# Five places of split weights, each at its own byte offset

## The chip, the cores and the metric

The kernel runs on one core of one Trainium2 chip. Its time is the device time of one execution in microseconds (us); the span of a profiled execution is the time from its first to its last instruction. Engines are named as in the profile: PE is TensorE's matmul, PEld its weight load, DVE VectorE, ACT ScalarE, POOL GpSimd, SP the engine that issues most transfers.

## The reference, cut to what matters

Two decoder layers on 256 tokens of width 1024, all in float32:

```
for l in range(2):
    z = rms_norm(x) @ w_in[l]                       # 1024 x 5632
    A = s5_branch(...); B = diff_attention(...)     # mixers on slices of z
    m = sigmoid(g_ssm) * (A @ w_proj_ssm[l]) + sigmoid(g_attn) * (B @ w_proj_attn[l])
    x = x + m @ w_out[l]
    h = rms_norm(x)
    x = x + (swiglu(h) if l == 0 else top-2-of-8 expert swiglu(h))   # inner width 2816
return rms_norm(x)
```

Nearly all of the work is the product of activations with weights that are read once from memory.

## The kernel before, in words

**Slots.** All large weights come as one stream of slots of 1 MiB, 128 partitions by 2048 float32 values (8192 bytes in a partition). There are eleven segments of 33 slots: segment 0 is the mixer of layer 0, segment 1 the dense feed-forward, segment 2 the mixer of layer 1, and then eight rounds, one for each expert.

**Split.** A product in full float32 is built from three products of rounded values. For each slot SP loads the raw weights (`load`, L660), ACT copies them rounded to fp32r (`act_split`, L599: "w_hi"), and DVE subtracts that from the raw slot (`dve_split`, L605: "w_lo"). `mm3` (L1936 to L1940) then issues three matmuls with the rounded parts of both operands: high by high on L1938, low activation by high weight or the reverse on L1939 and L1940.

**Roles.** A matmul has a stationary operand, which a weight load brings into the array, and a moving operand, which streams through it. In the gate and up slots of segment 1, and in three slots of each mixer (slots 1, 2 and 20), the weights are stationary (128x128) and 256 columns of activations move. In all other slots the activations are stationary and 512 columns of weights move: 24 such matmuls in a mixer slot or a down slot of segment 1, 12 in a slot of a round.

**Places.** The split weights of a slot lie in a place. `split_of` (L562) says which: three places lie one behind the other in the tiles `w_hi` and `w_lo`, and the rounds have two more, `w_hi_more0/1` and `w_lo_more0/1` (L343, L344), cut from areas that the mixers use before. Segments 0 to 2 go through the three places in turn (`i % NW`), rounds through five and at their end four (`ROUND_POS`). The number p that is counted is turned into a place by `(p + 2) % NW`: p = 0 is the third place of the tile, p = 1 the first, p = 2 the second.

**Addresses.** The areas of the activations, the raw slots and the places are laid out so that they begin at the same byte address modulo 512 (L233, L284), and the pieces that a matmul reads lie multiples of 512 bytes further on. So both operands of a matmul begin at the same residue. The one exception is `LEAD` (L47): the gate and up slots of segment 1 that are not in the first place begin 48 values, 192 bytes, later (`stationary`, L556). Slot 1 of segment 1 is in the first place and has no offset. The small tiles behind `w_lo`, the identity used by transposes among them, follow at whatever address comes next.

**Order.** The order of the work on every engine is written out by hand. ACT and DVE split two slots ahead in segments 0 to 2 and three ahead in a round. A split waits until the last matmul has read the place that it fills; a load waits until DVE has read the raw slot that it overwrites.

Of the kernel before, what the change touches and what calls it, by code (L numbers as in the profile page):

```python
# [9 lines left out]
F32R = mybir.dt.float32r  # L10
# [7 lines left out]
P = 128  # L18
# [25 lines left out]
SLOT = 2048  # L44
SEG = 33
NRAW, NW, AHEAD = 4, 3, 2
LEAD = 48  # L47
RAW_POS = [i % 4 if i < 24 else (i - 24) % 3 for i in range(SEG)]
RAW_USES = [RAW_POS.count(p) for p in range(NRAW)]
GROUP_BLOCK = 512  # L50
# [46 lines left out]
FFN_SLOTS = [("g", 0), ("u", 0)]  # L97
# [101 lines left out]
def trunk(nc, t):  # L199
    ctx = ExitStack()  # L200
    with ctx:
        here = [(nc.sbuf_base + 63) // 64 * 64]

        def at(name, shape, dt, addr):
            return nc.alloc_sbuf_tensor_at(name, list(shape), dt, offset=addr)

        def size(shape, dt):
            n = 2 if dt == BF16 else 4
            for s in shape[1:]:
                n *= s  # L210
            return (n + 31) // 32 * 32

        def sb(name, shape, dt=F32):
            a = here[0]
            here[0] += size(shape, dt)
            return at(name, shape, dt, a)

        def room(nbytes):
            a = here[0]
            here[0] += nbytes  # L220
            return a
# [7 lines left out]
        hTh = at("hT_hi", [P, KD, SEQ], F32R, a_hT)  # L229
        hTl = at("hT_lo", [P, KD, SEQ], F32R, a_hT + 8192)  # L230
        raw = sb("w_raw", [P, NRAW, SLOT])
        wh = sb("w_hi", [P, NW * SLOT + LEAD], F32R)
        here[0] += (a_hT - here[0]) % 512  # L233
        wl = sb("w_lo", [P, NW * SLOT + LEAD], F32R)
        ident = sb("ident", [P, P])
        identb = sb("identb", [P, P], BF16)
        maskb = sb("maskb", [P, P], BF16)
# [46 lines left out]
        here[0] += (a_hT - here[0]) % 512  # L284
        a_q, a_k, a_v = room(8192), room(8192), room(8192)
        a_u, a_yh, a_yl = room(4096), room(4096), room(4096)
        a_tab = room(32768)
        a_rr = room(16384)
        a_att = room(6144)
        qT = at("qT", [P, HEADS, SEQ], F32, a_q)  # L290
        kT = at("kT", [P, HEADS, SEQ], F32, a_k)
# [48 lines left out]
        bTh = at("eactT_hi", [P, 2, 4, P], F32R, a_hT)  # L340
        bTl = at("eactT_lo", [P, 2, 4, P], F32R, a_hT + 4096)
        rawx = at("w_raw_more", [P, 1, SLOT], F32, a_tab + 8192)
        whx = [at("w_hi_more0", [P, 1, SLOT], F32R, a_rr), at("w_hi_more1", [P, 1, SLOT], F32R, a_tab + 16384)]  # L343
        wlx = [at("w_lo_more0", [P, 1, SLOT], F32R, a_rr + 8192), at("w_lo_more1", [P, 1, SLOT], F32R, a_tab + 24576)]  # L344
        ysh = at("y_slots_hi", [P, D], F32R, a_yh)
        ysl = at("y_slots_lo", [P, D], F32R, a_yl)
        yrow = at("y_slots", [P, D], F32, a_yh)
# [205 lines left out]
            p = (RAW_POS if seg < 3 else ROUND_POS)[i]  # L553
            return raw[:, p, :] if p < NRAW else rawx[:, 0, :]

        def stationary(seg, i):  # L556

            if seg == 1:
                return i % NW != 1 and FFN_SLOTS[i][0] != "d"
            return False  # L560

        def split_of(seg, i):  # L562

            p = i % NW if seg < 3 else ROUND_POS[i]
            if p < NW:
                a = (p + 2) % NW * SLOT + (LEAD if stationary(seg, i) else 0)
                return wh[:, a:a + SLOT], wl[:, a:a + SLOT]
            return whx[p - NW][:, 0, :], wlx[p - NW][:, 0, :]

# [9 lines left out]
        def act_split(act, seg, i, r=None, ahead=False):  # L579

            s, val = landed(seg, i, r)
            act.wait_ge(s, val + 16 * ROUND_USES[ROUND_POS[i]] if ahead else val)

            if seg == 3 and (r is not PROLOGUE):
                back = before_in(ROUND_POS, i)
                if ahead:
                    s, val = used(3, back + SEG, r)
                elif back >= 0:
                    s, val = used(3, back, r)
                else:  # L590
                    s, val = used(3, back + SEG, r)
                    val = val - (NB if s is s_gu else USED_ROUND)
                act.wait_ge(s, val)
            elif seg == 3 or i < NW:
                if seg:
                    act.wait_ge(*used(seg - 1, i - NW + SEG))
            else:
                act.wait_ge(*used(seg, i - NW))
            nc.scalar.activation(split_of(seg, i)[0], raw_of(seg, i), ACT.Copy).then_inc(s_hi, 1)  # L599

        def dve_split(dve, seg, i, r=None, ahead=False):

            dve.wait_ge(s_hi, nslot(seg, i + (SEG + 1 if ahead else 1), r))
            h, l_ = split_of(seg, i)
            nc.vector.tensor_tensor(l_, raw_of(seg, i), h.bitcast(F32), ALU.subtract).then_inc(s_lo, 1)  # L605
# [8 lines left out]
        def parts(seg, i, k):  # L614
            return [a.rearrange("p (k n) -> p k n", k=k) for a in split_of(seg, i)]
# [1875 lines left out]
```

## Time and profile before

| what | us |
|---|---|
| median of 2 runs (lowest, highest) | 1452.74 (1451.63, 1453.85) |
| span of the profiled execution | 1453.1 |
| PE busy / PEld busy | 1426.3 / 1202.9 |
| DVE busy / ACT busy / POOL busy | 1179.7 / 884.7 / 141.4 |

The granted clock of TensorE over the span is 0.994 of full speed. The profiled execution took 1453.1 us from its first to its last instruction, which lies between the two timed runs. PE busy counts a matmul from its start to a modelled end, and matmuls overlap in the pipeline, so the distance from one start to the next, not the duration, is what a matmul costs.

### The profile page before, as it was taken

Reading aid. Unit: us, or ns where it says so; the run is one execution under the profiler, and the core shown is the slowest. Engines: PE = TensorE matmul, PEld = TensorE weight load, DVE = VectorE, ACT = ScalarE, POOL = GpSimd, SP = SyncE. Lnnn points to the kernel's source line nnn. Section 1 sums busy time; section 2 is a strip of 40 time slices with the busy share of each in tenths; the row PEclk is TensorE's granted clock in tenths of the full one; section 3 lists DMA queues with packets and bytes.
Section 4 is the critical chain, followed back from the end, with each engine's and each line's share of the span. In section 5 each row is a group of like instructions: output and inputs, shape, how many; then the busy total and the mean of one; then the engine's idle time right before and its main releaser. Section 6 shows DMA issues by size and latency. Waiting matters only on the chain.

```text
span 1453.1 us, 22261 instructions
## 1 busy us (share of the span) xinstructions
PE 1426.3 (98%) x8381; PEld 1202.9 (83%) x8381; DVE 1179.7 (81%) x1181; ACT 884.7 (61%) x879; POOL 141.4 (10%) x195
## 2 busy tenths in 40 slices
PE   8999999999999999999999999999999999999997
PEld 6887888999998888887888888888888888888875
DVE  7998886676467697876988988889898898898896
ACT  5334754534344345644768768777777777777774
POOL 1910100000000000101960000000000000000100
PEclk9999999999999999999999999999999999999999
DMA  7443445776455442454999999999999999999993
GB/s 285 136 180 121 156 159 189 261 246 233 151 189 192 174 160 97 151 188 161 365 413 390 406 363 399 380 364 413 353 398 394 354 404 370 379 397 347 419 376 145
DMA packets 94247, 408.87 MB, mean 281 GB/s; under 512 B 28769, under 2 KB 43233, under 8 KB 47714
## 3 DMA queue, kind: packets, MB, share of 16 engines
q1 hardware_dynamic: 75984, 391.37, 69.9%
q10 hardware_dynamic: 17042, 12.36, 2.6%
q0 software_dynamic: 1152, 4.19, 0.7%
q8 instruction: 46, 0.75, 0.2%
q14 instruction: 23, 0.19, 0.0%
HBM read 390.98 MB, written 14.16 MB: 279 GB/s over the span
## 4 chain that ended last, share of the span: by engine, by line
PE 78%; DVE 11%; DMA 3%; SPq 3%; issue 2%; ACT 2%; POOL 1%; DVEq 0%; POOLq 0%; ACTq 0%
PE psum L1938 25%; PE psum L1940 24%; PE psum L1939 24%; DVE w_lo L605 4%; SPq L696 3%; PE psum L1954 2%; DMA w_raw<-in_stream 2%; DMA x_normed<-y_rows,row_number 1%; ACT w_hi L599 1%; ACT square_out L993 0%; PE psum L2284 0%; PE psum L2005 0%; DVE s_r L1511 0%; ACT prob L1129 0%; PE psum L1987 0%
## 5 line engine op out<-in xcount | busy, mean ns | idle before, releaser
L605 DVE TENSOR_TENSOR w_lo<-w_raw,w_hi 128x2048 fp32r<-128x2048 f32 x267 | 607.9, 2293 | 130.2 <-ACT w_hi L599 129.4
L599 ACT ACTIVATE w_hi<-w_raw 128x2048 fp32r<-128x2048 f32 x267 | 509.4, 1915 | 251.1 <-PE psum L1940 191.5
L1938 PE MATMUL psum<-w_hi,hsT_hi 128*128 128x512 f32 x448 | 176.0, 393 | 0.8 <-DVE hsT_lo L1829 0.8
L1940 PE MATMUL psum<-w_lo,hsT_hi 128*128 128x512 f32 x448 | 174.5, 390 | 0.0
L1939 PE MATMUL psum<-w_hi,hsT_lo 128*128 128x512 f32 x448 | 174.3, 389 | 0.0
L1938 PE MATMUL psum<-w_hi,hT_hi 128*128 128x512 f32 x376 | 152.7, 406 | 1.8 <-ACT gate_ssm L1075 1.4
L605 DVE TENSOR_TENSOR w_lo_more<-w_raw,w_hi_more 128x2048 fp32r<-128x2048 f32 x56 | 128.2, 2289 | 24.3 <-ACT w_hi_more L599 23.6
L1940 PE MATMUL psum<-w_lo,hT_hi 128*128 128x512 f32 x376 | 147.4, 392 | 0.0
L1939 PE MATMUL psum<-w_hi,hT_lo 128*128 128x512 f32 x376 | 147.1, 391 | 0.0
L599 ACT ACTIVATE w_hi_more<-w_raw 128x2048 fp32r<-128x2048 f32 x56 | 107.1, 1913 | 21.6 <-DMA w_raw<-in_stream 12.4
L1938 PE MATMUL psum<-hT_hi,w_hi 128*128 128x256 f32 x416 | 116.6, 280 | 0.2 <-DVE hT_lo L1463 0.2
L1940 PE MATMUL psum<-hT_lo,w_hi 128*128 128x256 f32 x416 | 116.5, 280 | 0.0
L1939 PE MATMUL psum<-hT_hi,w_lo 128*128 128x256 f32 x416 | 116.3, 280 | 0.0
L1938 PE MATMUL psum<-w_hi_more,hsT_hi 128*128 128x512 f32 x256 | 101.2, 395 | 0.0
L1940 PE MATMUL psum<-w_lo_more,hsT_hi 128*128 128x512 f32 x256 | 99.8, 390 | 0.0
L1939 PE MATMUL psum<-w_hi_more,hsT_lo 128*128 128x512 f32 x256 | 99.6, 389 | 0.0
L1938 PEld LDWEIGHTS psum<-w_hi,hsT_hi 128*128 128x128 f32 x448 | 84.1, 188 | 17.8 <-DVE w_lo L605 1.0
L1940 PEld LDWEIGHTS psum<-w_lo,hsT_hi 128*128 128x128 f32 x448 | 84.1, 188 | 17.8
L1939 PEld LDWEIGHTS psum<-w_hi,hsT_lo 128*128 128x128 f32 x448 | 84.2, 188 | 17.0
L605 DVE TENSOR_TENSOR w_lo_more<-w_raw_more,w_hi_more 128x2048 fp32r<-128x2048 f32 x40 | 91.4, 2285 | 1.2 <-ACT w_hi_more L599 1.2
L1938 PE MATMUL psum<-w_hi,eactT_hi 128*128 128x512 f32 x224 | 89.7, 401 | 1.6 <-DVE eactT_lo L1871 1.6
L1940 PE MATMUL psum<-w_lo,eactT_hi 128*128 128x512 f32 x224 | 87.4, 390 | 0.0
(429 smaller groups left out, 2651.2 us busy)
## 6 DMA issues: line engine op xcount, KB each, us to landing
w_raw<-in_stream SPq DMA_DIRECT2D x323, 1024.0 KB, 6.9
w_raw_more<-in_stream SPq DMA_DIRECT2D x40, 1024.0 KB, 7.7
h_rows<-one_row ACTq DMA_DIRECT2D x10, 512.0 KB, 6.6
round_rows<-h_rows SPq DMA_DIRECT2D x7, 512.0 KB, 7.0
y_rows<-y_slots ACTq DMA_DIRECT2D x7, 512.0 KB, 9.2
y_rows<-one_row ACTq DMA_DIRECT2D x4, 512.0 KB, 6.2
gain_row<-in_gain_rows SPq DMA_DIRECT2D x3, 512.0 KB
x_tok<-in_x SPq DMA_DIRECT2D x2, 512.0 KB, 6.2
```

The source lines that it names most:

```text
L599: nc.scalar.activation(split_of(seg, i)[0], raw_of(seg, i), ACT.Copy).then_inc(s_hi, 1)
L605: nc.vector.tensor_tensor(l_, raw_of(seg, i), h.bitcast(F32), ALU.subtract).then_inc(s_lo, 1)
L696: sp.dma_start(zT[rows(g, q), j, :, :], quad(U4, g, j, q)).then_inc(s_zt, 16)
L1938: mm(out, lh, rh, start=start, stop=False)
L1939: mm(out, ll, rh, start=False, stop=False)
L1940: return mm(out, lh, rl, start=False, stop=stop)
L1954: i = nc.tensor.transpose(dst[:, k * P:(k + 1) * P], s, ident[:, :])
```

## The change

The single offset of 48 values goes, and with it the function `stationary`. Each of the five places gets a fixed offset of its own, in every segment and in both roles of the weights: 4, 8 and 16 values (16, 32, 64 bytes) for the three places in the tiles, 32 and 64 values (128, 256 bytes) for the two more places of the rounds. The two areas from which these are cut grow by 512 bytes each, and the tiles behind `w_lo` move down by 128 bytes.

```
-LEAD = 48
+LEADS = (4, 8, 16, 32, 64)
...
-        wh = sb("w_hi", [P, NW * SLOT + LEAD], F32R)
+        wh = sb("w_hi", [P, NW * SLOT + LEADS[NW - 1]], F32R)
         here[0] += (a_hT - here[0]) % 512
-        wl = sb("w_lo", [P, NW * SLOT + LEAD], F32R)
+        wl = sb("w_lo", [P, NW * SLOT + LEADS[NW - 1]], F32R)
...
-        a_tab = room(32768)
-        a_rr = room(16384)
+        lead3, lead4 = 4 * LEADS[NW], 4 * LEADS[NW + 1]
+        a_tab = room(32768 + (lead4 + 511) // 512 * 512)
+        a_rr = room(16384 + (lead3 + 511) // 512 * 512)
...
-        whx = [at("w_hi_more0", [P, 1, SLOT], F32R, a_rr), at("w_hi_more1", [P, 1, SLOT], F32R, a_tab + 16384)]
-        wlx = [at("w_lo_more0", [P, 1, SLOT], F32R, a_rr + 8192), at("w_lo_more1", [P, 1, SLOT], F32R, a_tab + 24576)]
+        whx = [at("w_hi_more0", [P, 1, SLOT], F32R, a_rr + lead3), at("w_hi_more1", [P, 1, SLOT], F32R, a_tab + 16384 + lead4)]
+        wlx = [at("w_lo_more0", [P, 1, SLOT], F32R, a_rr + 8192 + lead3), at("w_lo_more1", [P, 1, SLOT], F32R, a_tab + 24576 + lead4)]
...
-        def stationary(seg, i):
-
-            if seg == 1:
-                return i % NW != 1 and FFN_SLOTS[i][0] != "d"
-            return False
-
         def split_of(seg, i):
 
             p = i % NW if seg < 3 else ROUND_POS[i]
             if p < NW:
-                a = (p + 2) % NW * SLOT + (LEAD if stationary(seg, i) else 0)
+                a = (p + 2) % NW * SLOT + LEADS[(p + 2) % NW]
                 return wh[:, a:a + SLOT], wl[:, a:a + SLOT]
             return whx[p - NW][:, 0, :], wlx[p - NW][:, 0, :]
```

## Rows read from the trace of the kernel before

**Rows 1.** The chain that ended last, by line: feed-forward, then six of the rounds.

```profile
by line: PE psum L1938 32.0%; PE psum L1940 31.7%; PE psum L1939 31.5%; PE psum L1987 2.4%; PE psum L1980 2.1%; PE psum L1990 0.5%
by line: PE psum L1940 31.9%; PE psum L1938 31.9%; PE psum L1939 31.8%; PE psum L1954 2.6%; DMA w_raw<-in_stream 1.7%; PE psum L2284 0.9%; DVE w_lo L605 0.4%; ACT w_hi L599 0.3%; issue 0.1%; SPq L660 0.0%; ACT hsT_hi L1195 0.0%
```

**Rows 2.** Stretches: busy PE, PEld, DVE, ACT, POOL; PE clock, DMA share, GB/s.

```profile
255.00:447.00 192.00, 192.00 (x1563) 180.25 (x1562) 114.61 (x112) 77.11 (x61) 0.00 (x0) 0.98 0.63 212
692.56:785.98 93.42, 93.42 (x427) 77.39 (x427) 83.35 (x49) 71.31 (x49) 54.67 (x67) 1.00 1.00 396
879.28:972.58 93.30, 93.30 (x428) 77.29 (x426) 82.14 (x48) 69.70 (x49) 0.00 (x0) 1.00 0.96 383
```

**Rows 3.** Longest of PE's waits, all rounds: us in total, times, longest.

```profile
PE psum L1938 <- DVE eactT_lo L1871: 1.6, 2, 0.8
```

**Rows 4.** PE in order of time, a round's first seven slots: first and last of 84.

```profile
879.28 0.39 PE L1938 MATMUL psum<-w_hi,hsT_hi 128*128 128x512 f32 x1
...
898.09 0.39 PE L1940 MATMUL psum<-w_lo,hsT_hi 128*128 128x512 f32 x1
```

**Rows 5.** PE in order of time, slot 1 of segment 1 (no offset): first, last of 48.

```profile
260.45 0.28 PE L1938 MATMUL psum<-hT_hi,w_hi 128*128 128x256 f32 x1
...
266.08 0.28 PE L1940 MATMUL psum<-hT_lo,w_hi 128*128 128x256 f32 x1
```

**Rows 6.** The same for slot 2 of segment 2 (no offset): first, last of 48.

```profile
466.89 0.28 PE L1938 MATMUL psum<-hT_hi,w_hi 128*128 128x256 f32 x1
...
472.53 0.28 PE L1940 MATMUL psum<-hT_lo,w_hi 128*128 128x256 f32 x1
```

**Rows 7.** The same for slot 5 of segment 1 (192 bytes): first, last of 48.

```profile
282.55 0.28 PE L1938 MATMUL psum<-hT_hi,w_hi 128*128 128x256 f32 x1
...
288.09 0.28 PE L1940 MATMUL psum<-hT_lo,w_hi 128*128 128x256 f32 x1
```

**Rows 8.** The same for slots 2 and 3 of segment 1 (192 bytes): first, last of 96.

```profile
266.21 0.28 PE L1938 MATMUL psum<-hT_hi,w_hi 128*128 128x256 f32 x1
...
276.97 0.28 PE L1940 MATMUL psum<-hT_lo,w_hi 128*128 128x256 f32 x1
```

**Rows 9.** One line's durations (min/median/max ns) in those four kinds of slots, in turn.

```profile
L1939 PEld LDWEIGHTS psum<-hT_hi,w_lo x15: 188/192/192, 260.8 to 265.8; 128*128 128x128 f32 x15
L1939 PE MATMUL psum<-hT_hi,w_lo x15: 281/283/283, 260.9 to 266.0; 128*128 128x256 f32 x15
...
L1939 PE MATMUL psum<-hT_hi,w_lo x33: 276/276/283, 266.0 to 276.9; 128*128 128x256 f32 x33
...
L1939 PE MATMUL psum<-hT_hi,w_lo x16: 279/279/279, 282.7 to 288.0; 128*128 128x256 f32 x16
...
L1939 PEld LDWEIGHTS psum<-w_hi_more,hsT_lo x4: 187/187/187, 901.5 to 903.6; 128*128 128x128 f32 x4
L1939 PE MATMUL psum<-w_hi_more,hsT_lo x4: 389/389/389, 901.8 to 903.8; 128*128 128x512 f32 x4
```

**Rows 10.** PE in order of time, layer 0's mixer, ten steps behind a stall.

```profile
140.51 0.40 PE L1939 MATMUL psum<-w_hi,hT_lo 128*128 128x512 f32 x1
140.74 0.40 PE L1940 MATMUL psum<-w_lo,hT_hi 128*128 128x512 f32 x1
...
142.82 0.39 PE L1940 MATMUL psum<-w_lo,hT_hi 128*128 128x512 f32 x1
```

**Rows 11.** Groups by line, segment 1 alone: busy us, mean ns, idle before.

```profile
L1938 PE MATMUL psum<-hT_hi,w_hi 128*128 128x256 f32 x352 | 98.4, 280 | 0.2 <-DVE hT_lo L1463 0.2
L605 DVE TENSOR_TENSOR w_lo<-w_raw,w_hi 128x2048 fp32r<-128x2048 f32 x33 | 75.5, 2291 | 71.3 <-ACT w_hi L599 71.3
```

**Rows 12.** Costliest groups of the whole span: the splits.

```profile
L605 DVE TENSOR_TENSOR w_lo<-w_raw,w_hi 128x2048 fp32r<-128x2048 f32 x267 | 607.9, 2293 | 130.2 <-ACT w_hi L599 129.4
```

**Rows 13.** The chain by line in layer 0's and layer 1's mixer.

```profile
by line: DVE w_lo L605 17.7%; PE psum L1938 8.7%; SPq L696 8.3%; PE psum L1940 8.3%; PE psum L1939 8.3%; issue 4.7%; DMA w_raw<-in_stream 3.7%; DVE s_r L1511 2.2%; PE psum L1954 1.9%; ACT w_hi L599 1.7%; DVE rope_a L1487 1.5%; DVE rope_c L1
by line: PE psum L1938 23.1%; PE psum L1940 22.1%; PE psum L1939 22.1%; SPq L696 8.3%; PE psum L1954 4.3%; issue 2.3%; PE psum L2050 1.8%; DVE w_lo L605 1.6%; PE psum L2005 1.5%; PE psum L2066 1.2%; PE psum L2067 0.9%; DVE zT_by_lag L1677 0
```

## The prediction

> **What bounds the kernel.** I read the chain that ended last first, stretch by stretch. In the feed-forward of layer 0 and in the rounds some 95% of it is the three matmul lines of `mm3` [rows 1]; PE is busy through each of these stretches, the clock is at 2.4 GHz but for moments (1.00 and 0.98) [rows 2], and PE's longest wait over all eight rounds, 1.6 us in total, is nothing [rows 3]. A round takes 93.3 us because its matmuls take that long, so there a nanosecond off a matmul is a nanosecond off the end. The mixers differ: matmul lines hold 25% of layer 0's chain and 67% of layer 1's [rows 13], (0.253 x 232 + 0.673 x 233) = 215 us out of 361 us of such matmuls there (1440 steps of 226.6 and 288 of 120 ns, by the code's counts and the steps below), so I count a saving in a mixer at 0.6.
>
> Next the distance between matmul starts. In a round 83 steps take 18.81 us, 226.6 ns each, over all five places [rows 4]. 512 columns at 2.4 GHz are 213.3 ns, so 13.3 ns of each matmul is something else. With 256 columns (106.7 ns) and no offset the step is 120.0 ns (5.64 us in 47) [rows 6] and the like in slot 1 of segment 1 [rows 5]: again 13.3 ns too much. With 192 bytes of offset it is 117.9 ns (5.54 in 47) [rows 7], and in one stretch, the two offset slots that follow the slot without offset, 113.3 ns (10.76 in 95) [rows 8]. The durations agree: 283, 279 and 276 ns for the same matmul [rows 9]. So the step has several steady values between 6.6 and 13.3 ns over the columns, the offset is one thing that moves it, and what ran before is another.
>
> **What is removed, added, moved.** No instruction, wait or transfer is added or taken away on any queue. What changes are addresses.
>
> *512 moving columns, weights moving.* No row shows this role with an offset, so it is bounded. Upper bound of the gain: the best step that 256 columns have, 6.7 ns less [rows 6, 8]. The middle: what 192 bytes give in the steady case, 2.1 ns [rows 6, 7]. Zero: for it speaks that a weight load lasts 192 ns where 256 columns run without offset and 187 ns beside 512 columns, as if nothing stood in its way [rows 9]. A loss is possible too: behind a stall the 512-column step is 231.0 ns for ten steps (2.31 us), 4.4 ns more than in the steady state at the same addresses [rows 10]. I take 2.1 ns for the places with 64, 128 and 256 bytes, because the 13.3 ns is the same excess as that of 256 columns without offset, and 192 is a multiple of 64; for 16 and 32 bytes I take the nearest row, no offset, so nothing.
>
> Rounds: 33 slots of 12 matmuls. By `ROUND_POS` 7 slots lie in the third tile place (64 bytes), 7 and 5 in the two further places, 14 in the first two. 19 x 12 x 8 = 1824 matmuls x 2.1 ns = 3.8 us off. Mixers: 11 slots of 24 matmuls in the third place, two mixers, 528 x 2.1 x 0.6 = 0.7 us off. The down slots of segment 1 (16 bytes but for the last, 32) and the other mixer slots: 0.
>
> *256 moving columns, weights stationary.* In segment 1, 22 slots of 48 matmuls (3 x 352) [rows 11] have 192 bytes now, slot 1 excepted. The up slots go to 64 bytes and keep 117.9 by the same choice; the gate slots but the first go to 32 bytes and by the nearest row back to 120.0: 480 x 2.1 = 1.0 us lost. The two slots at 113.3 have that from their neighbours; I let them go as well: 48 x 4.6 more in each, 0.4 us. Bounds: 0 if 32 bytes do as well as 192; the six slots of the mixers with this role (16 and 32 bytes, now none) stay as they are.
>
> *Splits.* ACT and DVE write at the new offsets. In segment 1, where two thirds of the slots carry 192 bytes, a DVE split takes 2291 ns, against 2293 over all slots of these places [rows 11, 12]: an offset costs DVE nothing. For one of 16 bytes no row stands; the cover is large, DVE is busy for 82.1 us of a round of 93.3 [rows 2], and its 33 splits (75.6 us) would have to slow by 15% before DVE set the pace. *Identity and small tiles* move by 128 bytes; some 30 of a round's 426 matmuls use the identity, and at 2.1 ns either way that is below 0.6 us in all. *Transfers* are not touched, but a faster PE asks for slots sooner: 383 GB/s now, and the first round runs at 396 with a DMA share of 1.00 [rows 2], so a round can't go under 93.3 x 383 / 396 = 90.2 us. The 0.5 us a round that I forecast fits in that.
>
> Sum: -3.8 - 0.7 + 1.4 = -3.1 us against the profiled 1453.1, which stands 0.4 above the median of the runs: 1452.7 - 3.1 = **1449.6 us**.
>
> A rule speaks against the change. By the Trainium skill (TensorE: Matmul & The Clock Gate, step by step) PE has two independent read ports, one for the moving operand and one for the weight load, and loading the next weights takes no bandwidth from the running matmul. By that no offset could matter, and the time would stay at 1452.7. The trace disagrees at least in part: 120.0 and 117.9 ns for the same instructions with another start address.
>
> **Rivals.**
> *The moving role takes no notice* (0.27). The 226.6 ns would belong to 512 fp32r columns. For: the undisturbed weight load [rows 9], and a step that is the same in all five places [rows 4]. Against: the equal excess of 13.3 ns. Then only segment 1 moves, 0 to +1.4 us: 1452.7 to 1454.1. The skill's rule would give the lower end of this.
> *All offsets work alike* (0.22). Then all 3168 matmuls of the rounds gain 2.1 ns (6.7 us), the 264 of the down slots 0.6, the mixers' 1440 x 2.1 x 0.6 = 1.8, and segment 1 loses nothing: 1443.7. With the best step everywhere (0.04) it is 6.7 ns: 21.2 + 1.8 + 5.8, and 912 x 4.6 = 4.2 in segment 1: 1420, a round then at 90.6, just above what transfers allow.
> *Near offsets put the two reads in each other's way* (0.15), the side on which it gets slower. At 16 and 32 bytes the step could settle where it is now only behind stalls, 4.4 ns higher [rows 10]: 14 x 12 x 8 = 1344 matmuls in rounds 5.9 us, down slots 1.2, mixers 912 x 4.4 x 0.6 = 2.4, gates 1.4: +10.9, 1463.6; with the gains of the other places 1459. It decides against my forecast from 1.8 ns on at those places. 2% would take 13.5 ns, twice the whole excess of now.
> That the change does nothing it says is not a rival: the pieces that a matmul reads lie multiples of 512 bytes apart, so an offset of a place reaches each of its matmuls.
>
> **How the numbers follow.** My forecast has 0.29: its own range is 1446 to 1452. With the cases above that leaves 0.03 for something unseen. The range of 8 in 10 takes in no effect, all offsets alike with somewhat more than 2.1 ns, and the milder slow case: 1436 to 1461. 2%, about what a measurement of this kernel tells from no change, is 29 us: faster by that only in the best case, 0.04; slower 0.02; within 0.94.
>
> **What would show it.** The step in a round, place by place: 224.5 ns where the offset is 64 bytes or more and 226.6 at 16 and 32; 120.0 in the gate slots of segment 1 and 117.9 in the up slots; a round of 92.8 us; DVE splits at 2.29 us as before. Wrong I am if the places in a round do not differ, if a step lies over 228 ns, or if PE begins to wait for splits.

## The result and the profile after

| | us |
|---|---|
| before, median of 2 runs | 1452.74 |
| changed, median of 2 runs (lowest, highest) | 1465.97 (1465.80, 1466.13) |
| ratio of changed to before, 95% interval | 1.0089 (1.0060 to 1.0119) |
| span of the profiled execution | 1464.0 |

The changed kernel is 0.9% slower. The forecast was 1449.6 us, 3.1 us faster, with a range of 1436 to 1461: the kernel moved the other way, and by more than the range allows.

The head of the changed kernel's page, its busy times (share of the span) and the costliest group of splits:

```profile
span 1464.0 us, 22261 instructions
PE 1440.2 (98%) x8381; PEld 1200.0 (82%) x8381; DVE 1180.4 (81%) x1181; ACT 885.2 (60%) x879; POOL 139.2 (10%) x195
L600 DVE TENSOR_TENSOR w_lo<-w_raw,w_hi 128x2048 fp32r<-128x2048 f32 x267 | 608.3, 2293 | 132.8 <-ACT w_hi L594 131.5
```

There are as many matmuls as before and PE is busy for 13.9 us more. A split takes DVE 2293 ns, as before [rows 12]: the writes at new offsets cost nothing. PE's only wait over all rounds, and the chain by line in six of them:

```profile
PE psum L1933 <- DVE hsT_lo L1824: 0.8, 1, 0.8
...
by line: PE psum L1933 32.2%; PE psum L1935 32.2%; PE psum L1934 32.1%; PE psum L1949 2.5%; PE psum L2279 0.9%
```

The matmul lines still set the pace [rows 1, 3] (L1933 to L1935 are the former L1938 to L1940), so the time is in the steps from one matmul start to the next. Two stretches, segment 1 and a round, columns as in [rows 2]:

```profile
255.36:451.67 196.31, 195.82 (x1609) 182.70 (x1609) 121.05 (x123) 80.98 (x70) 1.41 (x4) 1.00 0.64 219
882.50:977.42 94.92, 94.92 (x427) 77.31 (x426) 82.05 (x48) 69.91 (x49) 0.00 (x0) 1.00 0.95 376
```

A round takes 94.9 us where it took 93.3. Each stretch from the first matmul of its segment to the first of the next, worked out from the two traces:

| stretch, us | before | changed | difference |
|---|---|---|---|
| up to the first such matmul | 20.7 | 20.5 | -0.2 |
| mixer of layer 0 | 234.0 | 234.8 | +0.8 |
| segment 1 | 199.0 | 196.3 | -2.7 |
| mixer of layer 1 | 238.8 | 240.9 | +2.0 |
| seven rounds | 653.2 | 664.6 | +11.4 |
| last round and end | 107.3 | 106.9 | -0.4 |

The sum is +10.9 us, 1464.0 against 1453.1. Two of these rows hold something that is not the change. In segment 1 the profiled execution of the kernel before ran for 6.8 us at the 1.2 GHz level of TensorE's clock: behind slot 21 come small matmuls of 64x16, and from within these to the tenth matmul of slot 22 the granted clock was half, where the changed kernel kept 2.4 GHz. The same stretch, before and changed (the clock is the third number from the end):

```profile
385.05:391.85 6.80, 6.80 (x52) 5.17 (x50) 2.18 (x2) 0.38 (x1) 0.00 (x0) 0.51 0.08 10
385.05:391.85 6.80, 6.80 (x88) 5.58 (x85) 2.89 (x2) 0.87 (x2) 0.00 (x0) 1.00 0.10 13
```

Step by step against step by step in the two traces, that stretch is 3.1 us of the -2.7; the other steps of segment 1 grew by 0.5 us (down slots +1.1, gate slots +0.4, up slots -0.9). In the last round the kernel before waits twice for the split activations, 1.6 us in all [rows 3], and the changed kernel does not; its steps grew there as in the other rounds. So by steps the change costs 13.1 us in the eight rounds and 0.5 in segment 1, and with the 2.8 us by which the mixers grew 16.4; the medians of the runs, two of each kernel, differ by 13.2.

Five neighbouring slots of one round show the step of each place: PE in order of time, first and last of the 12 matmuls of each slot, 11 steps.

```profile
882.50 0.39 PE L1933 MATMUL psum<-w_hi,hsT_hi 128*128 128x512 f32 x1
885.01 0.39 PE L1935 MATMUL psum<-w_lo,hsT_hi 128*128 128x512 f32 x1
885.24 0.40 PE L1933 MATMUL psum<-w_hi,hsT_hi 128*128 128x512 f32 x1
887.79 0.39 PE L1935 MATMUL psum<-w_lo,hsT_hi 128*128 128x512 f32 x1
888.02 0.39 PE L1933 MATMUL psum<-w_hi,hsT_hi 128*128 128x512 f32 x1
890.57 0.40 PE L1935 MATMUL psum<-w_lo,hsT_hi 128*128 128x512 f32 x1
890.80 0.39 PE L1933 MATMUL psum<-w_hi_more,hsT_hi 128*128 128x512 f32 x1
893.37 0.40 PE L1935 MATMUL psum<-w_lo_more,hsT_hi 128*128 128x512 f32 x1
893.60 0.39 PE L1933 MATMUL psum<-w_hi_more,hsT_hi 128*128 128x512 f32 x1
896.12 0.39 PE L1935 MATMUL psum<-w_lo_more,hsT_hi 128*128 128x512 f32 x1
```

64 bytes: 2.51 / 11 = 228 ns; 16: 2.55, 232; 32: 2.55, 232; 128: 2.57, 234; 256: 2.52, 229. Before it was 226.6 in every place [rows 4]. Over all rounds (steps under 250 ns, from the trace) the means are 230.1, 231.8, 232.6, 233.0 and 228.8 ns, against 227.0 to 227.5 before. Times 84 matmuls a round for each of the first four and 60 for the fifth, the differences are 0.22 + 0.40 + 0.44 + 0.50 + 0.08 = 1.64 us, the whole growth of a round (1.63 us). At its nanosecond times each place repeats a cycle of its own: at 16 bytes 235, 235, 230, 227; at 128 bytes 229, 238; at 256 bytes five or so slower steps behind the change of place and then 227, 227, 226 as before the change.

### The profile page after: what moved, and what is told of

Same layout as the page of the kernel before. It is cut to its first block, busy times and chain, and to the rows that moved or that the text cites. A ratio compares the mean times of both kernels' runs of the same rounds, so it can differ in the third digit from the quotient of the medians.

```text
span 1464.0 us, 22261 instructions
## 1 busy us (share of the span) xinstructions
PE 1440.2 (98%) x8381; PEld 1200.0 (82%) x8381; DVE 1180.4 (81%) x1181; ACT 885.2 (60%) x879; POOL 139.2 (10%) x195
## 4 chain that ended last, share of the span: by engine, by line
PE 93%; DVE 4%; ACT 1%; issue 1%; POOL 0%; DMA 0%; DVEq 0%; POOLq 0%; SPq 0%; ACTq 0%
PE psum L1933 29%; PE psum L1935 28%; PE psum L1934 28%; PE psum L1949 3%; DVE w_lo L600 1%; PE psum L2000 1%; PE psum L1975 1%; PE psum L1982 1%; PE psum L2045 1%; ACT square_out L988 0%; PE psum L2279 0%; DMA x_tok<-in_x 0%; ACT prob L1124 0%; PE psum L2061 0%; PE psum L2005 0%
## 5 line engine op out<-in xcount | busy, mean ns | idle before, releaser
L600 DVE TENSOR_TENSOR w_lo<-w_raw,w_hi 128x2048 fp32r<-128x2048 f32 x267 | 608.3, 2293 | 132.8 <-ACT w_hi L594 131.5
L1933 PE MATMUL psum<-w_hi,hsT_hi 128*128 128x512 f32 x448 | 178.0, 397 | 0.8 <-DVE hsT_lo L1824 0.8
L1935 PE MATMUL psum<-w_lo,hsT_hi 128*128 128x512 f32 x448 | 176.5, 394 | 0.0
L1933 PE MATMUL psum<-w_hi,hT_hi 128*128 128x512 f32 x376 | 153.5, 408 | 0.9 <-DVE hT_lo L1458 0.5
L1935 PE MATMUL psum<-w_lo,hT_hi 128*128 128x512 f32 x376 | 148.5, 395 | 0.0
L1933 PE MATMUL psum<-hT_hi,w_hi 128*128 128x256 f32 x416 | 116.8, 281 | 0.2 <-DVE hT_lo L1458 0.2
L1935 PE MATMUL psum<-hT_lo,w_hi 128*128 128x256 f32 x416 | 116.4, 280 | 0.0
L1933 PE MATMUL psum<-w_hi_more,hsT_hi 128*128 128x512 f32 x256 | 102.0, 398 | 0.0
L1935 PE MATMUL psum<-w_lo_more,hsT_hi 128*128 128x512 f32 x256 | 100.6, 393 | 0.0
L1935 PEld LDWEIGHTS psum<-w_lo,hsT_hi 128*128 128x128 f32 x448 | 84.1, 188 | 19.8
L1933 PEld LDWEIGHTS psum<-w_hi,hsT_hi 128*128 128x128 f32 x448 | 84.2, 188 | 19.3 <-DVE w_lo L600 1.0
L1933 PE MATMUL psum<-w_hi,eactT_hi 128*128 128x512 f32 x224 | 90.3, 403 | 0.1
L1935 PE MATMUL psum<-w_lo,eactT_hi 128*128 128x512 f32 x224 | 88.2, 394 | 0.0
```

Source lines behind the costliest of these rows:

```text
L1933: mm(out, lh, rh, start=start, stop=False)
L1935: return mm(out, lh, rl, start=False, stop=stop)
```

## The experiments

From these cycles came theory R: the step is set by the difference of the two operands' start addresses, modulo 256 bytes. Its rivals: W, the offset writes of ACT and DVE disturb PE's reads; and S, it is the change of offset from slot to slot that unsettles the step. Each ratio below is to runs of the kernel before made beside that run, with medians of 1452.3 to 1453.4 us.

**e1_zero: no offset anywhere.** The changed kernel with

```
-LEADS = (4, 8, 16, 32, 64)
+LEADS = (0, 0, 0, 0, 0)
```

> All five offsets are 0, so both operands of every mm3 matmul begin at the same residue, in segment 1 too. Theory R (the step between matmul starts is set by the difference of the two operands' start addresses, modulo 256 bytes, in the changed kernel 226.7 ns at 0 and at 256 bytes, 229.0 at 64, 231.7 at 16, 233.3 at 32, 233.5 at 128): 512-column steps back at 226.7, a round at 93.3 us; only the gate and up slots of segment 1 lose against the kernel before, 117.9 to 120.0 ns on about 1000 matmuls: +2 to +3 us, 1455 to 1456. Theory W (the splits' writes at offset addresses disturb PE's reads): the same here, since no write has an offset. Theory S (slots with different offsets one behind the other unsettle the step, the offset itself does not): the same here.

Measured 1456.01 us, ratio 1.0022 (1.0013 to 1.0032) to before. The 512-column steps are back at 226.7 ns. Slot 6 of segment 1, first and last of 48 matmuls:

```profile
289.08 0.28 PE L1933 MATMUL psum<-hT_hi,w_hi 128*128 128x256 f32 x1
294.72 0.28 PE L1935 MATMUL psum<-hT_lo,w_hi 128*128 128x256 f32 x1
```

5.64 / 47 = 120.0 ns: by the steps the old 192 bytes were worth 2.6 us in segment 1, as all three theories have it (the stretch itself, 198.5 us, is no longer than the 199.0 of before, in which the 3.1 us at the lower clock lie). The loss of the rounds comes from the offsets.

**e2_all128: one offset for all places**, `LEADS = (32, 32, 32, 32, 32)`.

> All five offsets are 128 bytes. R: every 512-column step settles at 233.5 ns, whatever ran before: rounds 396 x 6.8 ns = 2.7 us longer than 93.3, 96.0; down slots +1.8, mixers +5.9, so about 1480 us, slower than the changed kernel. S: one common offset unsettles nothing, 226.7 ns again, 1452 to 1455. W: slower than the kernel before, about as the changed kernel, 1460 to 1470, and no reason for a fixed cycle of steps.

Measured 1476.05 us, ratio 1.0163 (1.0146 to 1.0180). The first seven slots of a round, first and last of 84:

```profile
888.97 0.39 PE L1933 MATMUL psum<-w_hi,hsT_hi 128*128 128x512 f32 x1
908.26 0.40 PE L1935 MATMUL psum<-w_lo,hsT_hi 128*128 128x512 f32 x1
```

19.29 / 83 = 232.4 ns with no change of offset in them. S falls as the main cause. R had 1480: beside 229, 238 there is a second cycle of nine steps with nearly the same mean, and the mixers give less than I counted.

**e4_both128: both operands shifted.** As e2_all128, and

```
-        hsh = at("hsT_hi", [P, KD, P], F32R, a_k)
-        hsl = at("hsT_lo", [P, KD, P], F32R, a_k + 4096)
+        hsh = at("hsT_hi", [P, KD, P], F32R, a_k + 128)
+        hsl = at("hsT_lo", [P, KD, P], F32R, a_k + 4096 + 128)
...
+        (bTh, bTl (eactT) the same, 128 bytes further in a_hT; a_k grows by 512 bytes, a_tab by none)
```

> As the kernel with 128 bytes everywhere, but the stationary activations of the rounds (hsT, eactT, high and low) begin 128 bytes later too, so that in the rounds both operands have the same residue again, at another address; the mixers and segment 1 keep the difference of 128 bytes. R: rounds back at 93.3 us and 226.7 ns, mixers and down slots as with 128 bytes everywhere: about 1460 us. W: the splits write at the same offset addresses as with 128 bytes everywhere, so the rounds stay as slow as there (96 us under R's reading). S: no difference between the two kernels.

Measured 1460.05 us, ratio 1.0050 (1.0033 to 1.0067). The same 84 matmuls:

```profile
886.53 0.39 PE L1933 MATMUL psum<-w_hi,hsT_hi 128*128 128x512 f32 x1
905.35 0.39 PE L1935 MATMUL psum<-w_lo,hsT_hi 128*128 128x512 f32 x1
```

18.82 / 83 = 226.7 ns, while every split writes at the same residue as in e2_all128. W falls. Nor is it the address of one operand by itself: the weights begin 128 bytes late here as in e2_all128, where the step was 232.4, and the activations begin in e2_all128 at the residue that they have in the kernel before, where it was 226.6 [rows 4]. It is the difference of the two operands that counts. This is the run that decides.

**e3_sweep: five more offsets**, `LEADS = (24, 40, 60, 48, 56)`: 96, 160, 240 bytes in the tiles, 192 and 224 in the further places.

> Offsets of 96, 160 and 240 bytes for the three places in the tiles, 192 and 224 for the two more of the rounds: to read the 512-column step at five further offsets. R: each place has a cycle of steps of its own, all between 226.7 and about 234 ns, none as low as 226.7 unless an offset happens to suit; about 1462 to 1475 us. S and W: every place about alike, since each is an offset that differs from its neighbours', 229 to 232 ns.

One run, 1478.86 us, above R's range. Mean steps in the rounds 233.7 (96 bytes), 233.8 (160), 232.9 (240), 232.9 (192), 232.7 (224): all slow in the mean, as R has it, though their cycles differ. At 240 bytes the mean hides several. Slot 0 and slot 10 of one round, the same place (first and last of 12; then the first and the tenth):

```profile
891.49 0.40 PE L1933 MATMUL psum<-w_hi,hsT_hi 128*128 128x512 f32 x1
894.09 0.40 PE L1935 MATMUL psum<-w_lo,hsT_hi 128*128 128x512 f32 x1
...
919.96 0.40 PE L1933 MATMUL psum<-w_hi,hsT_hi 128*128 128x512 f32 x1
922.01 0.39 PE L1933 MATMUL psum<-w_hi,hsT_hi 128*128 128x512 f32 x1
```

2.60 / 11 = 236 ns and 2.05 / 9 = 228 ns at the same difference of addresses (slot 10 reads other pieces of the activations, 2048 bytes on), and slot 10 settles at 226.7, which R did not have. Slot 20, whose operands are at the very addresses of slot 0, takes 233.4 by the trace. So the difference does not fix the step alone.

**e5_fine: offsets within 16 bytes**, `LEADS = (1, 2, 3, 128, 8)`.

> Offsets of 4, 8 and 12 bytes for the three places in the tiles, 512 and 32 for the two more of the rounds: how fine the step sees the difference, and whether 512 is 0 again. R with a grain of 16 bytes: the three tile places stay at 226.7 ns as without an offset, 512 bytes at 226.7, 32 bytes at 233.3 as in the changed kernel. R without a grain: already 4 to 12 bytes change the cycle of steps, to some value between 227 and 235. A theory in which the step depends on the place's tile and not on its offset would give 32 bytes in the fifth place the 227 ns that 256 had there.

One run, 1469.90 us. The slot with 4 bytes and the one with 512, first and last of 12 each:

```profile
887.33 0.40 PE L1933 MATMUL psum<-w_hi,hsT_hi 128*128 128x512 f32 x1
889.93 0.40 PE L1935 MATMUL psum<-w_lo,hsT_hi 128*128 128x512 f32 x1
892.96 0.39 PE L1933 MATMUL psum<-w_hi_more,hsT_hi 128*128 128x512 f32 x1
895.47 0.39 PE L1935 MATMUL psum<-w_lo_more,hsT_hi 128*128 128x512 f32 x1
```

4 bytes, one value, give 2.60 / 11 = 236 ns, as slow as any offset tried; 8 bytes 233.5 and 12 bytes 229.0 in the mean. There is no grain of 16 bytes. 512 bytes behave as 256 did (227 once settled), and 32 bytes give 233.4 in the fifth place, near the 232.6 of the second place in the changed kernel: it is not the place.

**e6_all256: 256 bytes everywhere**, `LEADS = (64, 64, 64, 64, 64)`.

> All five offsets are 256 bytes. R with a period of 256 bytes: as with no offset anywhere, 226.7 ns with 512 columns and 120.0 ns with 256, 1455 to 1457 us. If the period is 512 or more, and the 227 ns that the fifth place kept in the changed kernel was chance, the steps have another cycle, up to 234 ns: up to 1476 us.

Measured 1455.93 us, ratio 1.0021 (1.0010 to 1.0032), the same as e1_zero, with steps of 226.7 and 120.0 ns. 256 bytes are no offset.

**e7_further: one part alone**, `LEADS = (0, 0, 0, 32, 64)`.

> One part of the change alone: 128 and 256 bytes for the two further places of the rounds, none for the three in the tiles. R: the mixers as before; segment 1 without its 192 bytes +2.5 us; in a round the 84 steps at 128 bytes cost 6.5 ns more each (0.55 us), and the slots behind a change of offset some 20 ns each (6 or so changes, 0.1 us): 8 x 0.65 = 5.2 us, so 1460 to 1461. S: half of the changes of offset from slot to slot are still there, so about half of the loss of the changed kernel in a round, 0.8 us, spread over all places.

Measured 1459.23 us, ratio 1.0044 (1.0032 to 1.0056). Slot 2 (no offset) and slot 3 (128 bytes) of a round:

```profile
887.61 0.39 PE L1933 MATMUL psum<-w_hi,hsT_hi 128*128 128x512 f32 x1
890.10 0.39 PE L1935 MATMUL psum<-w_lo,hsT_hi 128*128 128x512 f32 x1
890.33 0.40 PE L1933 MATMUL psum<-w_hi_more,hsT_hi 128*128 128x512 f32 x1
892.89 0.39 PE L1935 MATMUL psum<-w_lo_more,hsT_hi 128*128 128x512 f32 x1
```

226 and 233 ns: only the slots with 128 bytes are slow all through. A change of offset costs a few steps (slots at 256 bytes mean 229.0 ns, the settled step is 226.7); that share of S is real and small.

**e8_third: does history choose the step?** The kernel before with

```
-                return i % NW != 1 and FFN_SLOTS[i][0] != "d"
+                return i % NW == 0
```

> The kernel before, but in segment 1 only the third place keeps its 192 bytes (up slots and the first gate slot); the gate slots have none. To test whether the step has several steady values for one pair of addresses, chosen by what ran before. History: gate slots 120.0 ns, up slots behind them 113.3 as the one such pair in the kernel before, so segment 1 about 1 us shorter: 480 x (120.0 - 117.7) - 528 x (117.7 - 113.3) = -1.2 us; 1452. No history (192 bytes is 117.7 ns): up slots 117.7, +1.1 us, 1454 to 1455. The mixers and rounds as before.

Measured 1451.89 us, ratio 0.9987 (0.9976 to 0.9999). Gate slot 5 (no offset) and up slot 6 (192 bytes) of segment 1, first and last of 48 each:

```profile
283.20 0.28 PE L1938 MATMUL psum<-hT_hi,w_hi 128*128 128x256 f32 x1
288.83 0.28 PE L1940 MATMUL psum<-hT_lo,w_hi 128*128 128x256 f32 x1
288.95 0.28 PE L1938 MATMUL psum<-hT_hi,w_hi 128*128 128x256 f32 x1
294.28 0.28 PE L1940 MATMUL psum<-hT_lo,w_hi 128*128 128x256 f32 x1
```

5.63 / 47 = 119.8 and 5.33 / 47 = 113.4 ns. The up slots have the addresses of before, where slot 6 followed a gate slot at 117.9 [rows 7] and took 5.54 / 47 = 117.9 itself:

```profile
288.20 0.28 PE L1938 MATMUL psum<-hT_hi,w_hi 128*128 128x256 f32 x1
293.74 0.28 PE L1940 MATMUL psum<-hT_lo,w_hi 128*128 128x256 f32 x1
```

Behind a slot at 120.0 they run at 113.3, each time. History is shown. The writes of the splits do not explain it: in the kernel before, slots 3 and 6 both run while a gate slot with 192 bytes is being split, and take 113.3 [rows 8] and 117.9.

**e9_best: more such pairs.** The kernel before with places 33 x 256 bytes apart and

```
+PITCH = SLOT + 64
...
-                return i % NW != 1 and FFN_SLOTS[i][0] != "d"
-            return False
+                return i == 1 or FFN_SLOTS[i][0] == "u"
+            return i in (2, 20)
```

> Weights that move have no offset; weights that stand have 192 bytes only in a slot that directly follows a stationary slot without one: up slots of segment 1, slot 2 of each mixer, and slot 20 of each mixer, which stands alone. The tile places lie 8448 bytes apart (33 x 256), so that any slot may have its offset. R with history: 113.3 ns in all eleven up slots and in slot 2 of the mixers, 117.7 in slot 20, 120.0 in the gate slots and slot 1; rounds and down slots at 226.7. Against the kernel before: about 528 x 4.4 - 480 x 2.3 = -1.2 us in segment 1 and up to 0.8 us in the mixers: 1451 where the kernel before has 1453. Without history (192 bytes is 117.7 ns): 1454.

Measured 1453.00 us, ratio 1.0003 (0.9994 to 1.0012): missed. The up slots of segment 1 run at 113.3 ns, and by steps it is 0.9 us shorter than before, but the rounds are 93.55 us, 0.25 longer, 2.0 us over the eight. In each of them two slots without offset settle elsewhere, slot 2 and slot 20. Slot 2 and then slot 12, which has the same addresses, first and last of 12 each (L1939 to L1941 are `mm3` here):

```profile
882.34 0.39 PE L1939 MATMUL psum<-w_hi,hsT_hi 128*128 128x512 f32 x1
884.90 0.39 PE L1941 MATMUL psum<-w_lo,hsT_hi 128*128 128x512 f32 x1
...
910.13 0.39 PE L1939 MATMUL psum<-w_hi,hsT_hi 128*128 128x512 f32 x1
912.62 0.39 PE L1941 MATMUL psum<-w_lo,hsT_hi 128*128 128x512 f32 x1
```

2.56 / 11 = 233 and 2.49 / 11 = 226 ns. Equal addresses modulo 256 have a second steady step too. In the rounds only the 8448 bytes between places are new, which put the second place at 256 modulo 512 and the others at 0; what in that leads to the second step is open.

**e10_cut128 and e11_cut0: a shorter weight load.** e2_all128 and the kernel before, both with

```
-                        m = mm3(bank(2 + 4 * (j % 2) + (kind == "u"))[:, 0:n], hsh[:, nk * h + k, :], hsl[:, nk * h + k, :],
-                                H[:, k, :], L[:, k, :], start=(h == 0 and k == 0), stop=(nk * h + k == KD - 1))
+                        (the three matmuls one by one, with hsh and hsl [..., 0:32] and 32 rows of the bank,
+                         the first and the last of a chain with all 128)
```

> 128 bytes everywhere as before, but the gate and up slots of the rounds load only 32 of the 128 stationary columns (the first matmul of a chain and the last keep all 128), so rows 32 to 127 of these sums are left incomplete; moving operands and their number are the same. Reading RL (the two reads that disturb each other are the weight load of the next matmul and the moving operand of this one): with a quarter of the columns the load is over early, and the 512-column step falls from 233 ns to near 226 or below. Rival: the step hangs on the moving operand's start address alone (in the rounds all stationary operands start at 0 modulo 256): no change, 233 ns.

> The kernel before with the same cut: 32 of the 128 stationary columns in the gate and up slots of the rounds, the same rows left incomplete. RL: the 13.3 ns over the columns are in part the weight load's, so the step falls below 226.7 ns, and to the same value as with 128 bytes. Rival (the excess belongs to the moving operand): 226.7 as before.

One run each, 1471.56 and 1463.49 us. The first seven slots of a round, first and last of 84 (the three matmuls stand on lines of their own here), with 128 bytes:

```profile
888.41 0.39 PE L2335 MATMUL psum<-w_hi,hsT_hi 128*128 128x512 f32 x1
907.55 0.39 PE L2340 MATMUL psum<-w_lo,hsT_hi 128*32 128x512 f32 x1
```

and without an offset:

```profile
881.79 0.39 PE L2340 MATMUL psum<-w_hi,hsT_hi 128*128 128x512 f32 x1
901.00 0.39 PE L2345 MATMUL psum<-w_lo,hsT_hi 128*32 128x512 f32 x1
```

19.14 / 83 = 230.6 and 19.21 / 83 = 231.4 ns. Both readings fall. The cut does not lower the step to 226, it raises that of equal addresses by 4.7 ns; but with it the 128 bytes make no loss any more. So what the offset does hangs on the full 128 columns. The cut shortens the weight load (188 to 109 ns in the trace) and takes the matmul's output rows from 128 to 32 at once, so which of the two it is was not separated, and the excess is not simply the load's share. How the two reads act on each other stays open.

**e12_gate8: the version that beats both.** The kernel before, with offsets by slot in segment 1:

```
-            if seg == 1:
-                return i % NW != 1 and FFN_SLOTS[i][0] != "d"
-            return False
+            if seg == 1 and i % NW != 1 and FFN_SLOTS[i][0] != "d":
+                return 48 if i % NW == 0 else 2
+            return 0
...
-                a = (p + 2) % NW * SLOT + (LEAD if stationary(seg, i) else 0)
+                a = (p + 2) % NW * SLOT + stationary(seg, i)
```

> The kernel before, but in segment 1 the gate slots in the second place have 8 bytes, the up slots in the third keep 192. With 8 bytes the gate slots settled at 115.6 ns in the run with 4, 8 and 12 bytes; the state they leave behind decides the up slots: 113.3 or 117.7 ns. R with history: segment 1 is 480 x 2.1 = 1.0 us shorter than before if the up slots stay at 117.7, 1.0 + 528 x 4.4 = 3.3 us if they settle at 113.3: 1450 to 1452 where the kernel before has 1453. If the gate slots of that run owed their 115.6 ns to the down slots' 4 bytes in front of them, they go to another value here, between 113 and 120, and the time stays within 1 us of before.

Measured 1450.18 us, ratio 0.9982 (0.9974 to 0.9991). Gate slot 5 and up slot 6, first and last of 48 each:

```profile
282.62 0.28 PE L1938 MATMUL psum<-hT_hi,w_hi 128*128 128x256 f32 x1
288.06 0.28 PE L1940 MATMUL psum<-hT_lo,w_hi 128*128 128x256 f32 x1
288.17 0.28 PE L1938 MATMUL psum<-hT_hi,w_hi 128*128 128x256 f32 x1
293.50 0.28 PE L1940 MATMUL psum<-hT_lo,w_hi 128*128 128x256 f32 x1
```

5.44 / 47 = 115.7 and 5.33 / 47 = 113.4 ns. By steps segment 1 is 2.6 us shorter than before, near the 2.8 by which the medians differ (1452.98 to 1450.18); the stretch takes 193.3 us where the profile before has 199.0, and the other 3.1 us of that are the lower clock there.

## Why the prediction was wrong

**What bounds the kernel** was right: a nanosecond off or on a matmul of a round is one off or on the end, 1.64 us by steps against 1.63 by the round's length.

**512 moving columns, weights moving** is the step that failed. It took 2.1 ns off at 64 bytes and more, and nothing at 16 and 32: 3.8 us off in the rounds. The runs showed 2.6, 6.0 and 1.4 ns more at 64, 128 and 256, and 4.7 and 5.2 more at 16 and 32: 13.1 us on. The reason given was that 13.3 ns over the columns is the same excess in both roles, so that what cures the one cures the other. That was an analogy between two numbers; the runs (e1_zero, e2_all128, e3_sweep, e5_fine) show that for 512 columns equal addresses have the lowest mean step of the thirteen differences tried, 0 and twelve others, while for 256 columns their 120.0 ns is the highest (with 160 bytes in e3_sweep it is as high). The undisturbed weight load [rows 9] was no sign either way: beside the same 512 columns at 128 bytes the load lasts as long as before, and it is the matmul that takes longer, where before it took 389 ns.

```profile
L1934 PEld LDWEIGHTS psum<-w_hi_more,hsT_lo x4: 187/188/188, 890.8 to 892.9; 128*128 128x128 f32 x4
L1934 PE MATMUL psum<-w_hi_more,hsT_lo x4: 392/395/398, 891.0 to 893.1; 128*128 128x512 f32 x4
```

Why unequal addresses cost these nanoseconds is open.

**256 is no offset**: the prediction counted 256 bytes as one of the offsets that gain. e6_all256 shows that it does nothing; the fifth place lost only at its borders.

**256 moving columns, weights stationary**: forecast +1.4 us, measured by steps -0.6 (the -2.7 of segment 1 is the clock of the execution before, not these slots). Gate slots at 32 bytes took 118.3 ns in the mean (forecast 120.0), up slots at 64 bytes 115.6 (117.9), because half of them settled at 113.3. They do so in turn, 113.3 and 117.8, behind gate slots that all stand at 118.3, so the mean step of the slot before does not tell which. The prediction saw the 113.3 ns [rows 8] and that it came from the neighbours, and then let it go as if it were lost for good; e8_third shows that it can be had each time.

**The mixers** lost 2.8 us together, forecast -0.7; the same failed step, by the same steps in the trace (229.5 to 233.2 ns at the three places). Their steps grew by 3.8 us, so the factor of 0.6 was near (0.7).

**The splits, the transfers and the identity**: the first two were right, DVE 2293 ns, no new wait of PE, a round at 376 GB/s. For the identity no run moves it alone; the steps of the five places leave nothing of a round's growth for it.

**The rivals.** The one on the slow side had the mechanism in half: near offsets lose 4.4 ns (measured 4.7 and 5.2), 1459 to 1463.6 us. It erred in letting the others gain, or stay. With the growth by steps above at all places it would have been 1469 (measured 1466). That no weight was given to a loss at every offset is what made the range too narrow. Two of its figures do not follow from its counts: its matmuls at 16 and 32 bytes, the mixers' at 0.6, are 2155, so 3.1 us are used up from 1.4 ns on, not 1.8, and the 13.5 ns that make 2% are as much as the whole excess of 13.3, not twice as much.

**The rule of the Trainium skill** (TensorE: Matmul & The Clock Gate, step by step), that the next weight load takes no bandwidth from the running matmul, can't be read as a rule for the time here: the same instructions step by 226.7 or by 232.4 ns as the start addresses of the two operands are equal or 128 bytes apart (e4_both128, e2_all128). Whether bandwidth is what is lost, no run shows.

## What to carry to other kernels

Where matmuls with full weight loads follow each other without a gap, read the distance of their starts place by place, at the operands' start addresses modulo 256 bytes: a few nanoseconds a matmul were 1 to 2% of this kernel. An offset that helps with weights standing can harm with weights moving, so try each role by itself, and check that both operands moved together restore the old step before blaming the writes. Before a difference of two stretches is put down to the change, compare the granted clock in them: here 3.1 us of one difference were a fall to 1.2 GHz in the one profiled execution of the kernel before.

## What was not expected of the hardware

- The step sees a difference of one value: 4 bytes raise it from 226.7 to about 236 ns (e5_fine), while 256 and 512 bytes leave it (e6_all256, e5_fine).
- One pair of addresses has several steady steps, 113.3 and 117.7 ns with 256 columns, 226.7 and 233.3 with 512, kept for a whole slot. In e8_third the up slots took another one when only the slots before them were changed; in e9_best two slots of a round with the same addresses differ.
- Stationary operands of 32 columns in place of 128 made the 512-column step longer, 226.7 to 231.4 ns (e11_cut0), though their loads are shorter.
